# Gated expert rows added to the residual in DRAM by the scatter, in a two-layer mixture-of-experts trunk

## The diff under test

ScalarE multiplies the expert's output by the gates while it takes it out of PSUM. For that a second list, of gates beside tokens, is made by eight more matmuls in the routing, and the one-hot matrices are float32 instead of float16. The residual `x_res` is stored to `sum_dram` in the routing stage, together with 128 spare rows. The scatter is an accumulating DMA: it adds the 128 half rows to the rows of their tokens; each entry of an empty slot has a spare row. Each scatter waits until the one before it has landed. `y_dram` and VectorE's combining are gone: after layer 0 the sum is loaded back into `x_res`, and after layer 1 it is copied from DRAM to the output.

```diff
-FAR = 1.0e6
+FAR = 2048.0
...
-        y_dram = [nc.dram_tensor(f"y_dram{l}", [2 * ASSIGN, D // 2], F32, kind="Internal").ap() for l in range(LAYERS)]
+        sum_dram = [nc.dram_tensor(f"sum_dram{l}", [2 * T + P, D // 2], F32, kind="Internal").ap() for l in range(LAYERS)]
...
+            sp.wait_ge(y_added[1], 16 * EXPERTS)
+            sp.wait_ge(moe_over, 2)
             for t in range(NT):
-                sp.wait_ge(x_done, 12 + t + 1)
-                sp.dma_start(out[0, t * P:(t + 1) * P, :], x_res[:, t, :]).then_inc(out_stored, 16)
+                sp.dma_start(out[0, t * P:(t + 1) * P, :].rearrange("p (h f) -> (p h) f", h=2),
+                             sum_dram[1][2 * t * P:2 * (t + 1) * P, :]).then_inc(out_stored, 16)
...
                     pool.wait_ge(at_copied[l], wait_at)
+                    if not first:
+                        pool.wait_ge(y_added[l], e * 16)
                     alone(pool)
-                    g.indirect_dma_start(out=y_dram[l][:, :],
+                    g.indirect_dma_start(out=sum_dram[l][:, :],
                                          out_offset=bass.IndirectOffsetOnAxis(ap=at_out[:, s:s + 1], axis=0),
-                                         in_=y_sb[s], in_offset=None,
-                                         bounds_check=2 * ASSIGN - 1, oob_is_err=False).then_inc(y_stored[l][s], 16)
+                                         in_=y_sb[s], in_offset=None, compute_op=ALU.add,
+                                         bounds_check=2 * T + P - 1, oob_is_err=True).then_inc(y_added[l], 16)
...
                     act.dma_start(xn_dram[l][...], xn[:, t, :]...).then_inc(xn_stored, 16)
+                    act.dma_start(sum_dram[l][2 * t * P:2 * (t + 1) * P, :].rearrange("(p h) f -> p h f", h=2),
+                                  x_res[:, t, :].rearrange("p (h f) -> p h f", h=2)).then_inc(x_saved[l], 16)
+                act.dma_start(sum_dram[l][2 * T:2 * T + P, :], x_res[:, 0, 0:D // 2]).then_inc(x_saved[l], 16)
...
-                a.activation(y_sb[s], bank[6 + s][:], ACT.Copy).then_inc(sems["y_taken"], 1)
+                a.activation(y_sb[s], bank[6 + s][:], ACT.Copy, scale=gate_list[:, bass.ds(at, 1)]).then_inc(sems["y_taken"], 1)
...
-                for t in range(NT):
-                    act.dma_start(y_in[t], y_dram[l][4 * t * P:4 * (t + 1) * P, :].rearrange("(p r) f -> p (r f)", r=4)
-                                  ).then_inc(y_loaded[t], 16)
+                if l + 1 < LAYERS:
+                    act.wait_ge(y_added[l], 16 * EXPERTS)
+                    act.wait_ge(moe_over, l + 1)
+                    for t in range(NT):
+                        act.dma_start(x_res[:, t, :].rearrange("p (h f) -> p h f", h=2),
+                                      sum_dram[l][2 * t * P:2 * (t + 1) * P, :].rearrange("(p h) f -> p h f", h=2)
+                                      ).then_inc(sum_loaded[t], 16)
...
+                v.tensor_tensor(hot_tile, hot_tile, bt(gates[:].rearrange("p k t -> p (k t)"), TILES), ALU.mult).then_inc(hot_done, 1)
                 dve.wait_ge(lists_ready, l + 1)
-                link(v.tensor_scalar(list_pad, bank[4][:, 256:256 + TILES], 0.0, FAR, ALU.is_equal, ALU.mult))
-                (four more small operations, then rows_in and rows_out)
+                v.tensor_scalar(rows_in[:], bank[4][:, 256:256 + TILES], far_half[:], spare_row[:], ALU.add, ALU.min).then_inc(lists_done, 1)
+                dve.wait_ge(gates_ready, l + 1)
+                v.tensor_copy(gate_list[:], bank[6][:, 0:TILES]).then_inc(gates_listed, 1)
...
-                for t in range(NT):
-                    dve.wait_ge(y_loaded[t], 16 * (l + 1))
-                    for k in range(2):
-                        ins = v.scalar_tensor_tensor(x_res[:, t, :], y_in[t][:, k * D:(k + 1) * D], gates[:, k, t:t + 1],
-                                                     x_res[:, t, :], ALU.mult, ALU.add)
...
+                pe.wait_ge(hot_done, 2 * l + 2)
+                for a in range(2 * NT):
+                    last = mm(bank[6][:, 0:TILES], hot_slot[:, a, :], hot_tile[:, a, :],
+                              start=a == 0, stop=a == 2 * NT - 1)
+                last.then_inc(gates_ready, 1)
```

More of the change, by code:

```diff
@@ L95, in trunk @@
         step_count = sb("step_count", [P, 2 * NT])
-        assign1 = sb("assign1", [P, 2, NT])
-        half_m2 = sb("half_m2", [P, 1])
+        token2 = sb("token2", [P, 2, NT])
+        far_half = sb("far_half", [P, 1])
+        spare_row = sb("spare_row", [P, 1])
         eps = sb("eps", [P, 1])
@@ L114, in trunk @@
         rows_in = sb("rows_in", [P, TILES], I32)
-        rows_out = sb("rows_out", [P, TILES], I32)
+        gate_list = sb("gate_list", [P, TILES])
         at_in = sb("at_in", [P, 2], I32)
@@ L164, in trunk @@
         xe_loaded = [[sem(f"xe_loaded{l}_{s}") for s in range(2)] for l in range(LAYERS)]
-        y_stored = [[sem(f"y_stored{l}_{s}") for s in range(2)] for l in range(LAYERS)]
+        y_added = [sem(f"y_added{l}") for l in range(LAYERS)]
+        x_saved = [sem(f"x_saved{l}") for l in range(LAYERS)]
+        gates_listed = sem("gates_listed")
+        gates_ready = sem("gates_ready")
         over_xe = [sem(f"over_xe{l}") for l in range(LAYERS)]
@@ L173, in trunk @@
         waits_alone = sem("waits_alone")
-        y_loaded = [sem(f"y_loaded{t}") for t in range(NT)]
+        sum_loaded = [sem(f"sum_loaded{t}") for t in range(NT)]
         out_stored = sem("out_stored")
@@ L253, in trunk @@
         over_e = r2(2080, OVER + 1)
[L254 to L261, removed]
+        hot_slot = scratch[:, 1280:1280 + 2 * NT * P].rearrange("p (k s) -> p k s", k=2 * NT)
+        hot_token = scratch[:, 2304:2304 + 2 * NT * TILES].rearrange("p (k s) -> p k s", k=2 * NT)
+        hot_tile = scratch[:, 2680:2680 + 2 * NT * TILES].rearrange("p (k s) -> p k s", k=2 * NT)
         ring3 = [area3[:, b * T:(b + 1) * T] for b in range(8)]
@@ L434, in _ @@
             for t in range(NT):
-                sp.wait_ge(y_loaded[t], 16)
+                sp.wait_ge(sum_loaded[t], 16)
             for n in (0, 1, 2, 4, 5):
@@ L462, in _ @@
             link(g.memset(eps[:], EPS))
-            link(g.memset(half_m2[0:SLOTS], -2.0))
-            link(g.memset(half_m2[SLOTS:P], -1.0))
+            link(g.memset(far_half[0:SLOTS], FAR))
+            link(g.memset(far_half[SLOTS:P], FAR + 1.0))
+            link(g.iota(spare_row[:], [[1, 1]], base=2 * T, channel_multiplier=1, allow_small_or_imprecise_dtypes=True))
             link(g.memset(mask_row[:, 0:CHUNK], 1.0))
@@ L477, in _ @@
             link(g.iota(steps[:], [[SLOTS, STEPS]], base=SLOTS, channel_multiplier=0, allow_small_or_imprecise_dtypes=True))
-            link(g.iota(assign1[:], [[1, 2], [2 * P, NT]], base=1, channel_multiplier=2, allow_small_or_imprecise_dtypes=True))
+            link(g.iota(token2[:], [[0, 2], [2 * P, NT]], base=-int(FAR), channel_multiplier=2, allow_small_or_imprecise_dtypes=True))
             link(g.memset(ident[:], 0.0))
@@ L508, in gather, with scatter @@
                                          bounds_check=2 * T - 1, oob_is_err=False).then_inc(xe_loaded[l][s], 16)
-                def scatter(s, e, wait_at):
+                def scatter(s, e, wait_at, first=False):
                     pool.wait_ge(m["y_taken"], e + 1)
                     alone(pool)
-                    g.tensor_copy(at_out[:, s:s + 1], rows_out[:, bass.ds(e, 1)]).then_inc(at_copied[l], 1)
+                    g.tensor_copy(at_out[:, s:s + 1], rows_in[:, bass.ds(e, 1)]).then_inc(at_copied[l], 1)
                     pool.wait_ge(at_copied[l], wait_at)
+                    if not first:
+                        pool.wait_ge(y_added[l], e * 16)
                     alone(pool)
-                    g.indirect_dma_start(out=y_dram[l][:, :],
+                    g.indirect_dma_start(out=sum_dram[l][:, :],
                                          out_offset=bass.IndirectOffsetOnAxis(ap=at_out[:, s:s + 1], axis=0),
-                                         in_=y_sb[s], in_offset=None,
-                                         bounds_check=2 * ASSIGN - 1, oob_is_err=False).then_inc(y_stored[l][s], 16)
-                pool.wait_ge(x_done, 8 * l + 4)
+                                         in_=y_sb[s], in_offset=None, compute_op=ALU.add,
+                                         bounds_check=2 * T + P - 1, oob_is_err=True).then_inc(y_added[l], 16)
+                pool.wait_ge(x_done, 4 * (l + 1))
                 for s in range(2):
@@ L534, in moe_rows @@
                 next_rows(2, 0, 3)
-                with pool.Fori(0, EXPERTS // 2 - 2) as i:
+                pool.wait_ge(x_saved[l], 16 * (NT + 1))
+                for s in range(2):
+                    next_rows(s + 3, 1 - s, 2 * s + 4)
+                    scatter(s, s, 2 * s + 5, first=s == 0)
+                with pool.Fori(1, EXPERTS // 2 - 2) as i:
                     for s in range(2):
@@ L551, in over_scatter @@
                 def over_scatter(j):
```

(67 more changed lines are left out.)

## The computation

```python
x = x + mix                                   # the mixer's output
h = rms_norm(x, norm2_g[i])
# top-1 group, then the two best experts of that group
gates = grp_p * top_p / jnp.sum(top_p, axis=-1, keepdims=True)
...
def expert_block(args):
    xr, e = args
    return (jax.nn.silu(xr @ w1[e]) * (xr @ w3[e])) @ w2[e]     # 1024 -> 512 -> 1024
...
y_assign = yb[dest] * gate_sorted[:, None]
out = jnp.zeros((T, D)).at[tok_sorted].add(y_assign)
x = x + out
```

## Baseline

| | |
|---|---|
| time, median of 3 runs | 1757.79 us (1756.46 to 1759.24) |
| the profiled execution: its own time, and its span | 1766.45 us, 1764.6 us |
| busy share of the span: PE, DVE, ACT, POOL | 81%, 25%, 19%, 16% |
| DMA packets and bytes | 91250 packets, 473.13 MB, 268 GB/s on average |
| chain that ended last: PE, DMA, DVE, POOL | 55%, 25%, 7%, 4% |
| of it, waits for `ring<-in_moe_w` (expert weights) | 23% |

### Profiler output for the unedited kernel

One profiled execution on the slowest core, in us unless ns is written; L12 is line 12 of the kernel. 1 busy time (PEld: TensorE's weight loads), 2 busy tenths in 40 slices (PEclk: granted clock), 3 DMA queues, 4 the chain that ended last, 5 costly groups with the idle time before them and its releaser, 6 DMA issues.

```text
span 1764.6 us, 16980 instructions
## 1 busy us (share of the span) xinstructions
PE 1434.9 (81%) x6028; PEld 647.4 (37%) x6028; DVE 441.5 (25%) x858; ACT 328.2 (19%) x629; POOL 278.0 (16%) x381
## 2 busy tenths in 40 slices
PE   5995796988877877887699999995987787788783
PEld 3442243332222322332466766653322232232231
DVE  1799414111101101110433433324110101101112
ACT  2555310000000000000334434310100000000000
POOL 0688000111111111111000000001111111111100
PEclk9998786999899989999699999987988989989897
DMA  9022006789999999997800301206889999999995
GB/s 334 13 95 95 0 36 250 286 349 378 413 403 386 410 396 407 398 409 287 330 1 1 144 1 48 96 36 260 342 362 359 397 400 399 405 402 373 411 397 214
DMA packets 91250, 473.13 MB, mean 268 GB/s; under 512 B 19676, under 2 KB 19676, under 8 KB 40261
## 3 DMA queue, kind: packets, MB, share of 16 engines
q1 hardware_dynamic: 78500, 443.12, 62.7%
q0 software_dynamic: 10400, 16.82, 2.6%
q10 hardware_dynamic: 2304, 12.58, 1.8%
HBM read 466.43 MB, written 23.33 MB: 278 GB/s over the span
## 4 chain that ended last, share of the span: by engine, by line
PE 55%; DMA 25%; DVE 7%; SPq 4%; POOL 4%; issue 3%; ACT 1%; ACTq 0%; POOLq 0%; DVEq 0%
DMA ring<-in_moe_w 23%; PE banks L1255 18%; PE banks L1272 8%; PE banks L1364 7%; PE banks L1204 5%; POOL scratch L496 4%; SPq L317 3%; PE banks L1397 3%; PE banks L1153 2%; DVE banks L846 2%; PE banks L1245 1%; PE banks L1458 1%; PE banks L1263 1%; PE banks L1411 1%; PE banks L1438 1%
## 5 line engine op out<-in xcount | busy, mean ns | idle before, releaser
L1255 PE MATMUL banks<-ring,scratch 128*64 128x512 f32 x2016 | 511.8, 666 | 174.9 <-DMA ring<-in_moe_w 164.4
L1255 PEld LDWEIGHTS banks<-ring,scratch 128*64 128x64 f32 x2016 | 159.3, 153 | 524.0 <-issue 523.0
L989 DVE COPY scratch<-banks 128x256 f32<-128x256 f32 x65 | 27.6, 425 | 825.4 <-PE banks L1263 825.4
L1272 PE MATMUL banks<-ring,scratch 128*64 128x512 f32 x976 | 224.6, 602 | 3.0 <-DVE scratch L989 3.0
L661 ACT ACTIVATE scratch<-banks 64x512 f32<-64x512 f32 x65 | 38.3, 589 | 638.0 <-PE banks L1255 638.0
L514 POOL COPY at_out<-rows_out 128x1 int32 (+1 forms) x64 | 11.7, 183 | 752.4 <-ACT scratch L665 752.4
L496 POOL TENSOR_TENSOR scratch<-scratch 128x512 f32<-128x512 f32 x88 | 112.0, 1273 | 62.8 <-ACT scratch L633 50.7
L1364 PE MATMUL banks<-hT,ring 128*128 128x512 f32 x256 | 120.3, 615 | 0.8 <-DVE hT L803 0.8
L1153 PE MATMUL banks<-hT,ring 128*128 128x512 f32 x256 | 113.6, 604 | 0.7 <-issue 0.7
L1272 PEld LDWEIGHTS banks<-ring,scratch 128*64 128x64 f32 x976 | 66.4, 137 | 114.8 <-issue 108.1
L1204 PE MATMUL banks<-ring,area 128*128 128x512 f32 x200 | 99.3, 650 | 10.6 <-ACT area L643 9.6
(11 more groups left out here) (207 smaller groups left out, 1164.0 us busy)
## 6 DMA issues: line engine op xcount, KB each, us to landing
ring<-in_moe_w SPq DMA_DIRECT2D x374, 1024.0 KB, 13.3
area<-in_moe_w SPq DMA_DIRECT2D x12, 1024.0 KB, 15.6
ring<-in_attn_w_qkv SPq DMA_DIRECT2D x12, 1024.0 KB, 15.9
ring<-in_conv_w_in SPq DMA_DIRECT2D x8, 1024.0 KB, 10.8
area<-y_dram ACTq DMA_DIRECT2D x8, 1024.0 KB, 7.9
ring<-in_conv_w_out SPq DMA_DIRECT2D x4, 1024.0 KB
xn_dram<-area ACTq DMA_DIRECT2D x8, 512.0 KB, 2.6
hT<-in_moe_w SPq DMA_DIRECT2D x4, 1024.0 KB, 12.3
```

The lines of the kernel that those rows point to most:

```text
L1255: last = mm(bank[2 + s][q * SLOTS:(q + 1) * SLOTS, :], xeT[s][:, j, h, :], w[:, c, :], start=c == 0, stop=c == NC - 1)
L1272: last = mm(bank[6 + s][q * SLOTS:(q + 1) * SLOTS, :], hidT[s][:, j, :], w2c[:, j, q * 512:(q + 1) * 512], start=j == 0, stop=j == 3)
```

## Measured

The edit cost 1.6% of the run time.

| | before | after |
|---|---|---|
| time, median | 1757.27 us (4 runs, 1756.46 to 1759.24) | 1786.32 us (4 runs, 1776.72 to 1791.99) |
| the profiled execution, its span | 1766.45 us, 1764.6 us | 1776.72 us, 1774.9 us |
| ratio after to before | | 1.0158, 95% interval 1.0113 to 1.0203 |

The changed kernel is slower by 29 us, 1.6%. Its profiled execution was its quickest one, and that of before was 9 us above its median, so the two traces differ by 10 us only; they are used for where time went, and sums are taken from the medians.

A forecast was written before the change was run, and what follows sets the result against it. The prediction took the DMA engines to bound most of both expert loops. From 1757.8 us, 19 (spare rows) + 25 (read) + 4 (routing) - 16 (shorter ends) gave 1790, stated as 1786 us, range 1758 to 1825.

The forecast's parts named there:

- What bounds the kernel: Both expert loops: DMA engines 0.97 busy over 861 us while TensorE waits for weights, so added scatter work moves the end.
- The spare rows: Scatters in the expert loops: 64 more half rows moved at 90 ns over 16 engines, 0.36 us an expert, 19 us.
- Reading and adding to the destination: Scatters in the loops: reading 128 destination rows costs up to 38 us, two thirds of that taken, 25 us.
- The sum: Whole kernel: 1757.8 + 19 + 25 + 4 - 16 = 1790 us, said as 1786 since the read's size is open downwards.
- The shorter ends and the routing: Layer ends: about 10 us less at the kernel's end, 6 less after layer 0; routing 4 us more for both layers.
- The serial scatters: Expert loops: scatters that run one after another hide behind an expert's 16 us, with no term in the sum.
- The other side: Read and spare rows pass in gaps, loops cost 4 us or less, ends bring 1748 us; faster by over 0.2%: 0.18.

## Looking back

### Why the prediction was right, and which of its terms were not

**The main cause.** The scatter that adds, and the spare rows with it, make the DMA engines work longer in the expert loops, where TensorE waits for weights that come through the same engines. Put back to overwriting, with all else as in the change, the kernel took 1750.5 us instead of 1785.8; with the empty slots skipped as well, 1738.6 us. Of the 47 us between, adding to the 64 rows that carry data accounts for 32 and the spare rows for 15. The rest of the change brought 18 us, and 47 - 18 is the 29 us lost. Two traces, of the changed kernel and of the same with overwriting scatters, differ by 31 us; TensorE's longer waits for weights are 22 of them. About 6 are at the ends of the layers: 4 as the last scatter of each lands some 2 us later, and 2 as ScalarE waits for scatters that land one behind the other.

**What bounds the kernel: right.** The forecast said that the DMA engines bound 861 us of the loops, so that their further work moves the end. From before the change to after it, TensorE's waits for weights rose from 164 to 189 us, as many as before in number. Between overwriting and adding scatters alone they rose from 164 to 185.

**The spare rows: right in kind, too dear.** The forecast charged 64 further moves at 90 ns over 16 engines, 19 us. They cost 12.0 us with overwriting scatters and 15.0 us with adding ones. The 90 ns is the queue's packet time for one row, and as the engines' mean busy share reads up to 1.01, some packet times overlap; so the queue's time over 16 need not be what the weights lose.

**Reading and adding to the destination: too cheap, and wrong in shape.** The forecast took it as proportional to the rows and put two thirds of a move for each of 128, 25 us. It is 35.3 us with 128 rows and 32.3 us with 64: halving the rows hardly lowers it, yet with no rows at all it is 1.1 us. This is the step that failed. By the queue's time the proportion holds: adding took 1.5% of the 16 engines' span more than overwriting with 64 rows and 2.9% more with 128, which is 26 and 52 us if divided evenly over the engines. The kernel lost more than that with 64 rows and less with 128. So what an added row costs the weights is not its share of the mean engine time, and what it is was not settled. That adding costs engine time is shown (with the same 25.45 MB the software queue took 3.7% overwriting and 6.6% adding); that this time goes into the read of the destination is not, for the profile's count of bytes read, 462.23 MB, is the same for adding and overwriting, and with hardly a row moved too. The Trainium skill has the read in "DMA: Bandwidth & Descriptors", section "Rules for kernel authors": an accumulating DMA reads its destination and writes it later. The trace agrees as far as an adding scatter takes longer: the one at the end of layer 0, with nothing else on the DMA engines and all 128 entries moved, took 4.67 us to land adding and 2.77 overwriting.

**The sum: close by luck in part.** The terms gave 1790 us, and the forecast took 4 us off because the read might be cheaper; it was dearer. The terms had 7 us too much for the spare rows, 10 too little for the adding, and 6 too little for what the rest of the change gains. These nearly cancelled, and the measured 1786.3 us lies nearer to the forecast than its terms deserve.

**The shorter ends and the routing: right in sign, too small.** The forecast had 16 us for the ends, less 4 for the routing, 12 us in all; all that is not scatter traffic brought 18.3 us. In the traces the end of the kernel gained 8.2 us (24.1 to 15.9 us behind the last product; 13.8 with overwriting and skipped slots), where 10 were forecast. The end of layer 0 gained 2.8 us instead of 6, since the longer landing of the last scatter, adding and with spare rows, took 2.3 back; with overwriting and skipped slots it gained 5.1. The routing lost 2.0 us in layer 1 (from the last logits' product to the first of the experts, 29.9 to 31.9) and nothing in layer 0. Some 5 us of the 18 are in no stage that the traces of single executions can name.

**The serial scatters: hidden in the loops, not quite at the end of layer 0.** The forecast put them at nothing, hidden behind an expert's 16 us. With hardly a row moved, a kernel with all the waits and GpSimd's longer scatter instruction (1608 instead of 1025 ns) took 1.1 us more than its overwriting twin. In a trace of the changed kernel GpSimd waited for a landing three times, 13.8 us in all, each time at a layer's end. ScalarE may not take up the products of the further tile, which ends layer 0, before all scatters have landed. In one trace of the changed kernel that held the chain up by 3.0 us, in another not at all, and with overwriting scatters by 0.6. An adding scatter of full size without the wait was not tried: two of them could touch the same row at once.

**The other side.** The way to a faster kernel was named as reads and spare rows that pass in gaps between the weights, with 1748 us. The loops showed no such gaps: overwriting with skipped slots, the kernel was at 1738.6 us, and each kind of row added to that.

### What to carry to other kernels

Where DMA engines bound a loop, an accumulating transfer is priced by its rows that really land, and the price is to be measured, as it follows neither the bytes nor the mean engine time: here 64 added half rows of 2 KB cost 40 us over 65 scatters, as against 9 for 64 overwritten ones. Moving arithmetic from an idle engine into such a DMA buys only what it takes off the stage's end, 18 us here, and the sum pays only if the accumulation costs the DMA engines less than that. Pointing empty entries at spare rows cost a further 15 us; skipping them gave the same output for 1770.9 instead of 1785.8 us.

### What the runs showed of the hardware that was not expected

- The cost of adding is not proportional to rows: over a kernel with hardly a row moved (1730.8 us), 64 half rows a scatter add 40 us and 128 add 55 us. Overwriting adds 9 and 21 us. The queue's time for adding does go by rows, 1.5 and 2.9% of the 16 engines' span.
- An adding scatter has 64 packets more than an overwriting one of the same 128 entries (14560 against 10400 over 65), and takes GpSimd 1.61 instead of 1.03 us, moved rows or not; with hardly a row moved both together are worth 1.1 us, inside the noise.
- Adding all rows to 128 fixed rows takes the time of adding them to scattered ones, 1784.8 against 1785.8 us.
- With nothing else on the DMA engines, a scatter of 128 moved entries lands in 4.67 us adding and in 2.77 overwriting.
- Which partitions hold the empty entries may matter: with slots dealt in steps of eight the skipping kernel went from 1.0079 to 1.0137 of before, while the mean busy share of the engines fell from 0.98 to 0.97.
